# A hybrid decoder block: row preparation of the second half moved into earlier units, last unit's low parts moved forward

**Profile.** How to read it: one execution, slowest core, us unless ns; L and a number is a source line. 1 busy time by engine, 2 the same in 40 slices (tenths; PEclk the granted TensorE clock), 3 DMA queues, 4 the chain that set the end, 5 groups by cost and what they waited for, 6 DMA issues and landing times.

```text
span 1930.5 us, 22429 instructions
## 1 busy us (share of the span) xinstructions
PE 1878.8 (97%) x8338; PEld 1548.4 (80%) x8338; DVE 1097.6 (57%) x1269; ACT 811.7 (42%) x940; POOL 1141.8 (59%) x426
## 2 busy tenths in 40 slices
PE   6999899989999999999999899999999999999998
PEld 5888688868788788888888688888888888888886
DVE  6788896999555654545454744444543124433435
ACT  6365864775464533333333533333333232222234
POOL 2477486955652566656664655555555666766663
PEclk9999999999999999999999999999999999999999
DMA  6113223262869353353344623332342765555455
GB/s 188 49 55 105 82 66 109 66 223 72 279 202 287 112 150 109 120 174 114 120 128 139 211 88 103 116 102 87 103 134 105 272 246 196 196 196 193 178 196 218
DMA packets 240944, 284.19 MB, mean 147 GB/s; under 512 B 12094, under 2 KB 166206, under 8 KB 240362
## 3 DMA queue, kind: packets, MB, share of 16 engines
q1 hardware_dynamic: 240874, 283.25, 44.3%
HBM read 200.89 MB, written 82.31 MB: 147 GB/s over the span
## 4 chain that ended last, share of the span: by engine, by line
PE 84%; POOL 5%; DVE 4%; issue 2%; ACT 2%; DMA 2%; SPq 0%; POOLq 0%; DVEq 0%; ACTq 0%
PE ps L2097 20%; PE ps L2098 20%; PE ps L2099 20%; PE acc L2097 7%; PE acc L2099 7%; PE acc L2098 7%; DVE a_lo L1839 1%; PE ps L2122 1%; DVE t_sum L1863 1%; POOL w_lo L790 1%; DMA w_raw<-in_w_in 0%; DVE acc L1789 0%; POOL f_lo L1002 0%; PE ps L2254 0%; POOL glu L813 0%
## 5 line engine op out<-in xcount | busy, mean ns | idle before, releaser
L918 POOL TENSOR_TENSOR t_lo<-t_sum,t_hi 128x2048 fp32r<-128x2048 f32 x44 | 205.6, 4673 | 167.1 <-ACT t_hi L1351 167.1
L912 POOL TENSOR_TENSOR b_lo<-m_raw,b_hi 128x1536 fp32r<-128x1536 f32 x44 | 157.1, 3570 | 183.3 <-ACT b_hi L1346 119.9
L1002 POOL TENSOR_TENSOR f_lo<-f_raw,f_hi 128x2048 fp32r<-128x2048 f32 (+1 forms) x42 | 179.9, 4283 | 132.2 <-ACT f_hi L1500 127.8
L2097 PE MATMUL ps<-h_hi,w_hi 128*128 128x512 f32 x512 | 202.2, 395 | 0.7 <-POOL w_lo L790 0.7
L2098 PE MATMUL ps<-h_lo,w_hi 128*128 128x512 f32 x512 | 200.3, 391 | 0.0
L2099 PE MATMUL ps<-h_hi,w_lo 128*128 128x512 f32 x512 | 200.2, 391 | 0.0
L1863 DVE TENSOR_TENSOR t_sum<-m_raw 128x512 f32<-128x512 f32 x88 | 140.9, 1621 | 99.1 <-PE acc L2099 90.8
L1500 ACT CAST f_hi<-f_raw 128x2048 fp32r<-128x2048 f32 (+1 forms) x42 | 74.3, 1769 | 267.1 <-PE ps L2099 172.0
L2097 PE MATMUL ps<-wd_hi,f_hi 128*128 128x512 f32 x462 | 180.0, 390 | 1.4 <-POOL wd_lo L1009 1.4
L2098 PE MATMUL ps<-wd_lo,f_hi 128*128 128x512 f32 x462 | 179.9, 389 | 0.0
L2099 PE MATMUL ps<-wd_hi,f_lo 128*128 128x512 f32 x462 | 179.9, 389 | 0.0
(11 more groups left out here) (246 smaller groups left out, 4689.1 us busy)
## 6 DMA issues: line engine op xcount, KB each, us to landing
f_raw<-f_scr SPq DMA_DIRECT2D x35, 1024.0 KB, 4.9
wd_raw<-in_w_down SPq DMA_DIRECT2D x60, 512.0 KB, 6.6
f_scr<-fs SPq DMA_DIRECT2D x110, 256.0 KB, 2.1
m_raw<-in_w_gate SPq DMA_DIRECT2D x88, 256.0 KB, 4.0
m_raw<-in_w_up SPq DMA_DIRECT2D x88, 256.0 KB, 5.1
w_raw<-in_w_in SPq DMA_DIRECT2D x32, 512.0 KB, 5.4
f_scr<-gt SPq DMA_DIRECT2D x44, 256.0 KB, 2.0
xt<-in_x SPq DMA_DIRECT2D x16, 512.0 KB, 6.1
```

The source lines that it names most:

```text
L912: g.tensor_tensor(b_lo[b][:, :, :, :], m_raw[b][:, 0:3], f32(b_hi[b][:, :, :, :]), ALU.subtract).then_inc(s_mlo, 1)
L918: g.tensor_tensor(t_lo[b][:, :, :, :], t_sum[b][:, :, :, :], f32(t_hi[b][:, :, :, :]), ALU.subtract).then_inc(s_mlo, 1)
L1002: g.tensor_tensor(f_lo[j % 3][:, 0:n], f_raw[j % 2][:, 0:n], f32(f_hi[j % 3][:, 0:n]), ALU.subtract).then_inc(s_dlo, 1)
L2097: pe.matmul(bank, lhs[0](c), rhs[0](c), start=first, stop=False, skip_group_check=more)
```

**Starting point.**

| | before |
|---|---|
| median of 3 runs | 1930.99 us (1927.78 to 1932.85) |
| profiled execution, time / span | 1932.37 us / 1930.5 us |
| TensorE busy | 1878.8 us (97%) |
| VectorE busy | 1097.6 us (57%) |
| ScalarE busy | 811.7 us (42%) |
| GpSimd busy | 1141.8 us (59%) |
| chain that ended last | TensorE 84%, GpSimd 5%, VectorE 4% |

**Reference program.**

```
h    = rmsnorm(x);  x_lru, g_lru, v_cm, g_cm = split(h @ w_in)        # 1024 x 2048
c    = conv4(x_lru);  r, i = sigmoid(block_diag(c))
y_lru = scan(a(r), sqrt(1 - a^2) * i * c) * gelu(g_lru)
d    = conv31(v_cm * sigmoid(g_cm));  y_cm = silu(layernorm(d))
x    = x + concat(rmsnorm(y_lru), rmsnorm(y_cm)) @ w_out
x    = x + (silu(rmsnorm(x) @ w_gate) * (rmsnorm(x) @ w_up)) @ w_down
out  = rmsnorm(x)
```

**Modification.** Six of the second half's eight row tiles (8 to 13) are loaded, measured and scaled in units 1 and 2 (from zero), three in each, in slots of their own; tiles 14 and 15 follow in unit 3. The turns start three chunks sooner, and the high parts are put between the steps of unit 3's evacuation. In the last unit the first two wo_lo stand at place 12 with c_lo between them, the others, the centring, the scan and the first row at 13 to 15. GpSimd waits for all wo_lo before the input of the scan. Behind the last unit some norm steps change places.

```diff
-        xt = [... enumerate((168, 172, 176, 160, 164))]
+        xt = [... enumerate((168, 172, 176, 160, 164, 200, 208, 212))]
...
-        W_OUT_AT = (15, 15, SPLIT_AT, SPLIT_AT)          # SPLIT_AT = 16, CONV_END = 25
+        W_OUT_AT = (12, 12, 13, 13)
-        CENTRE_AT_LAST, ROW_AT = SPLIT_AT, (SPLIT_AT, CONV_END)
-        X_NORM_AT = (7, 8, 9, 10, 12, 13, 14, 15)
-        X_LO_AT = (9, 10, 11, 12, 14, 15, 16, 17)
-        SHORT_AT, C_LOW_AT = 12, 14
-        SCAN_AT_LAST = SPLIT_AT
+        CENTRE_AT_LAST, ROW_AT = 13, (15, CONV_END)
+        X_EARLY = {NJ - 3: range(TPH, TPH + 3), NJ - 2: range(TPH + 3, NT - 2)}
+        X_NORM_AT = {NT - 2: 13, NT - 1: 14}
+        X_LO_AT = (10, 11, 12, 14, 15, 16, 17, 19)
+        SHORT_AT = 12
+        SCAN_AT_LAST = 14
-        TURN_FIRST = {(1, 0, 0): 0, (1, 0, 4): 1, (1, 1, 0): 2, (1, 1, 4): 3}
+        TURN_FIRST = {(0, 1, 5): 0, (1, 0, 3): 1, (1, 0, 7): 2, (1, 1, 3): 3}
-        TURN_REST = {(0, 0, 1): 4, (0, 0, 5): 5, (0, 1, 1): 6, (0, 1, 5): 7}
+        TURN_REST = {(0, 0, 0): 4, (0, 0, 4): 5, (0, 1, 0): 6, (0, 1, 4): 7}
...
 (GpSimd, last unit)
                     y_lo_part(0)
+                    pool.wait_ge(s_wlo, PPAIRS + WOQ)
...
 (GpSimd, behind the units)
             gated_input(UNITS - 1)
+            decay(UNITS - 1)
             fold(1, "var")
+            decay_square(UNITS - 1)
             pool.wait_ge(s_yst[0], 16 * UNITS // 2)
             y_lo_part(2)
-            decay(UNITS - 1)
-            decay_square(UNITS - 1)
...
 (ScalarE, unit 3)
-                if u == NJ - 1:
-                    for g in range(TPH, TPH + 3):
-                        x_std(g)
-                evacuate(u, 0, False)
-                if u == NJ - 1:
-                    x_hi(TPH); x_std(TPH + 3); x_hi(TPH + 1); x_std(TPH + 4)
-                    x_hi(TPH + 2); x_hi(TPH + 3); x_std(TPH + 5)
+                evacuate(u, 0, False, range(TPH, TPH + 1) if u == NJ - 1 else ())
                 if u >= 1:
                     two_minus(u - 1)
-                evacuate(u, 1, False)
+                if u == NJ - 1:
+                    x_hi(TPH + 1); x_std(NT - 2); x_hi(TPH + 2); x_std(NT - 1)
+                evacuate(u, 1, False, range(TPH + 3, TPH + 6) if u == NJ - 1 else ())
...
 (ScalarE, end of units 1 and 2)
+                if u in X_EARLY:
+                    for g in X_EARLY[u]:
+                        x_std(g)
...
 (ScalarE, last unit)
                     w_out_hi(0)
                     c_split(u)
+                    w_out_hi(1)
                     norm_rms_cm(0, 6)
-                    w_out_hi(1)
+                    w_out_hi(2)
+                    w_out_hi(3)
...
 (VectorE)
+                if u in X_EARLY and place == CONV_END:
+                    for g in X_EARLY[u]:
+                        x_norm(g)
...
-                if place == C_LOW_AT:
-                    c_low(u)
                 for n in range(WOQ):
                     if place == W_OUT_AT[n]:
                         w_out_lo(n)
+                        if n == 0:
+                            c_low(u)
...
+            scan(UNITS - 1)
             norm_scale(1)
-            scan(UNITS - 1)
```

More of the change, by code:

```diff
@@ L140, in hybrid_block @@
         y_lo = [at(f"y_lo{n}", [P, KD, P], F32R, o * KIB) for n, o in enumerate((96, 124, 156, 164, 180, 132))]
-        xt = [at(f"xt{s}", [P, D], F32, o * KIB) for s, o in enumerate((168, 172, 176, 160, 164))]
+        xt = [at(f"xt{s}", [P, D], F32, o * KIB) for s, o in enumerate((168, 172, 176, 160, 164, 200, 208, 212))]
         gw_raw = at("gw_raw", [P, NJ, 2, P], F32, 180 * KIB)
@@ L380, in xb @@
         def xb(g):
-            return g if g < 5 else g - 5 if g < TPH else g % 3
+            return g if g < 5 else g - 5 if g < TPH else (0, 1, 2, 5, 6, 7, 0, 1)[g - TPH]
         def x_loaded(g):
             b = xb(g)
-            return (s_x[b], 16 * sum(xb(o) == b for o in range(g + 1))) if b < 3 else (s_xr[b - 1], 16)
+            if b >= 3:
+                return ((s_xr[2], 16), (s_xr[3], 16), (s_xr[0], 32), (s_xr[1], 16), (s_xr[0], 32))[b - 3]
+            return s_x[b], 16 * sum(xb(o) == b for o in range(g + 1))
         def aux_x(g):
@@ L558, in _ @@
             for u in range(UNITS):
+                if u in X_EARLY:
+                    for g in X_EARLY[u]:
+                        load_x(g)
                 if u == NJ - 1:
                     load_raw(2 * u + 4)
-                    for g in range(TPH + 3, NT):
+                    for g in range(NT - 2, NT):
                         load_x(g)
@@ L579, in _ @@
                     load_raw(2 * u + 5)
-                if u == NJ - 2:
-                    for g in range(TPH, TPH + 3):
-                        load_x(g)
                 if 1 <= u < UNITS - 1:
@@ L1105, in norm_swish, with evacuate @@
                 a.activation(nsq[m][:, :, :], nd[m][:, :, :], ACT.Square).then_inc(s_sq2, 1)
-            def evacuate(u, st, first):
+            def evacuate(u, st, first, between=()):
                 s = u % 2
@@ L1121, in evacuate @@
                     a.copy(xl[:, PAD4 + st * TILE:PAD4 + (st + 1) * TILE], ps[2 * st]).then_inc(s_free[2 * st], 1)
+                    if between:
+                        x_hi(between[0])
                     if st == NS - 1:
@@ L1125, in evacuate @@
                             short_product(u, 1)
+                            if between:
+                                x_hi(between[1])
                             short_product(u, 2)
+                            if between:
+                                x_hi(between[2])
                         else:
@@ L1264, in _ @@
                     gate_functions(u - 1)
-                if u == NJ - 1:
-                    for g in range(TPH, TPH + 3):
-                        x_std(g)
                 if u == N0 + 2:
                     norm_swish(0)
-                evacuate(u, 0, False)
-                if u == NJ - 1:
[L1273 to L1279, removed]
+                evacuate(u, 0, False, range(TPH, TPH + 1) if u == NJ - 1 else ())
                 if u >= 1:
                     two_minus(u - 1)
-                evacuate(u, 1, False)
+                if u == NJ - 1:
+                    x_hi(TPH + 1)
+                    x_std(NT - 2)
+                    x_hi(TPH + 2)
+                    x_std(NT - 1)
+                evacuate(u, 1, False, range(TPH + 3, TPH + 6) if u == NJ - 1 else ())
                 if u < UNITS - 1:
@@ L1285, in _ @@
                 if u == NJ - 1:
[L1286 to L1290, removed]
                     x_hi(TPH + 6)
+                    x_hi(TPH + 7)
                 if u == UNITS - 1:
@@ L1294, in _ @@
                     c_split(u)
+                    w_out_hi(1)
                     norm_rms_cm(0, 6)
-                    w_out_hi(1)
+                    w_out_hi(2)
+                    w_out_hi(3)
                 if u >= 1:
                     root(u - 1)
-                if u == NJ - 1:
-                    x_hi(TPH + 7)
                 if 2 * u + 3 < PPAIRS:
@@ L1310, in _ @@
                     norm_rms_lru(0, 6)
-            w_out_hi(2)
-            w_out_hi(3)
             gates(UNITS - 1, range(1))
@@ L1316, in _ @@
             squares_lru(1)
-            squares_cm(1)
             gates(UNITS - 1, range(1, NS))
             gate_functions(UNITS - 1)
+            squares_cm(1)
+            two_minus(UNITS - 1)
             y_split(2)
             y_split(3)
-            two_minus(UNITS - 1)
             def h2_copy(w):
@@ L1353, in _ @@
             row_std(0)
+            root(UNITS - 1)
             norm_rms_lru(1, 7)
             norm_std(1, 6)
-            root(UNITS - 1)
             for w in range(NT):
@@ L1695, in add_row @@
                     dve.wait_ge(s_rms, w // 4 + 1)
-                dve.wait_ge(s_xr[w % 4], 16 * (w // 4 + 1 + (w % 4 >= 2)))
+                dve.wait_ge(s_xr[w % 4], 16 * (w // 4 + 1 + (2, 1, 1, 1)[w % 4]))
                 line = row[w % 4]
@@ L1730, in beside @@
                     for g in range(TPH):
-                        if place == X_NORM_AT[g]:
-                            x_norm(TPH + g)
                         if place == X_LO_AT[g]:
                             x_lo(TPH + g)
+                        if X_NORM_AT.get(TPH + g) == place:
+                            x_norm(TPH + g)
                 if place == CENTRE_AT and u == N0:
```

**Forecast.** TensorE was taken to bound this half of the kernel, its products back to back except in two places. Gains of 7.5 + 3 = 10.5 us, less 1 us, gave 1930.99 - 9.5 = 1921.5 us, range 1915 to 1928.

**Outcome.** New time over old: 0.9946, so faster.

The changed kernel takes 1919.76 us (median of 4 runs, 1918.93 to 1920.56) against 1931.18 us of the kernel before measured beside it (4 runs, 1927.78 to 1932.85): a ratio of 0.9946, 95% interval 0.9934 to 0.9958, or 11.4 us less. The forecast was 1921.5 us.

A forecast was written before the change was run, and what follows sets the result against it.

The forecast's parts named there:

- The hand-over: Between the row halves, 198 to 240 us: gain about 6.5 of 8.3 us idle plus about 1 us of clock.
- about 2 us of waits: Between the row halves: some 2 us of short waits stay, as VectorE still has eight low parts and two scalings.
- The place that was forecast for the largest: Largest of some 2 us of short waits: where the second half's first pair waits for the fourth low part.
- The first gain: The gain between the row halves moves everything behind it; no other engine is ahead of TensorE between 240 and 298 us.
- The start of the output projection: TensorE idles 5.32 us for wo_lo, clock 0.80; VectorE then sets the pace, so only about 3 us stay won.
- VectorE's own time: At the output projection's start: VectorE works without a break, four low parts take twice 6.97 us.
- Less 1 us for reordered norms: Behind the start of the output projection: reordered norms take 1 us off the 10.5 us gain.
- The strongest way to the other side: Early row work delays gating of units two and three, low parts chain turns, half clock: 1938 us; slower: 0.06.

The follow-up runs named there:

- the row part alone: Kernel before plus everything of the change up to unit 3, the last unit and what follows as before: 1923.68 us, ratio 0.9957.
- the last-unit part alone: Kernel before plus only the changes in and behind the last unit, second-half rows as before: 1928.41 us, ratio 0.9988.

**Why the prediction was right.**

**The main cause.** The change is faster because six of the second half's eight row tiles no longer pass through ScalarE's measuring and VectorE's scaling while TensorE changes from one half of the rows to the other. TensorE's idle time in that stretch fell from 8.3 to 2.9 us and its granted clock rose from 0.96 to 1.00; the last input product was done 7.7 us sooner. With the row part alone the kernel took 1923.7 us, 8.3 us faster than before; with the measuring and scaling put back and the rest of the change kept it took 1936.3 us, a ratio to the kernel before of 1.0024 against 0.9946 for the whole change. (Probably not all of that distance is the measuring's price, since the sooner turns, which were kept, then come ahead of their rows.) Put back one at a time, the old turn places (1919.5 us) and the old order of evacuation and high parts (1920.1 us) make no difference that can be measured. So neither the new places nor the new order is needed alone for the gain, and the early rows are; both put back together were not tried, nor early measuring without early scaling.

**The hand-over, 7.5 us forecast, 7.7 us measured.** The forecast said that ScalarE measured rows between its other work, that VectorE had room for three scalings before unit 3, and that about 2 us of waits would stay. VectorE's idle time there fell from 6.80 to 2.20 us and its unit started 0.2 us later. The mechanism was right, but that the total is met to 0.2 us is partly luck, for its two terms missed in opposite directions. About 6.5 us were forecast from idle time and 1 us from the clock; idle time gave 8.26 - 2.94 = 5.3 us, and the other 2.4 us are work that ran faster: behind the wait of 4.25 us, products took up to 0.77 us in the kernel before, and behind the waits of the changed kernel none took more than 0.48 us. The waits that stayed are 2.94 us in two places, before the second and the sixth turn. The place that was forecast for the largest, where the second half's first pair waits for the fourth low part, has none; the larger one (1.65 us) stands four chunks later in that pair, before the sixth turn, which waits for the fifth low part. That low part was late because of a scaling ahead of it on VectorE, which took 3.49 us instead of 1.28 while a GpSimd operation ran beside it. VectorE's timeline of the changed kernel there, and then GpSimd's:

```profile
212.80 1.28 DVE L1563 SCALAR_TENSOR_TENSOR xt<-xt,rstd,g_row 128x1024 f32<-128x1024 f32 x1
...
216.70 3.49 DVE L1563 SCALAR_TENSOR_TENSOR xt<-xt,rstd,g_row 128x1024 f32<-128x1024 f32 x1
...
221.43 1.28 DVE L1571 TENSOR_TENSOR h_lo<-ps,h_hi 128x512 fp32r<-128x512 f32 x2
```

```profile
216.71 2.40 POOL L845 TENSOR_TENSOR cv<-cv,prod 128x1024 f32<-128x1024 f32 x1 [8.41 <-ACT prod L1174]
```

**The first gain moved everything behind it.** The forecast took this from the absence of another engine ahead of TensorE between 240 and 298 us. The stretch from 241 to 404 us holds 0.7 us of idle time before and after, so it held.

**The start of the output projection, 3 us forecast, 3.8 us measured** (11.5 us ahead at its first product, 7.7 us before it). That VectorE sets the pace was right: TensorE's wait for wo_lo (5.3 us) is gone, and a wait of 2.05 us for the first row has come. That wait costs less than it seems, for 14 products at half clock, which took 0.57 to 0.77 us each behind the wait of before, have gone with it: at the norm sums behind the second row tile the lead is still 11.6 us. The term that was mis-sized is VectorE's own time, with the low parts taken as twice 6.97 us. They take 10.82 us, mostly because GpSimd now waits until they are through: without that wait the last four alone took 9.09 us instead of 4.86, and the kernel took 1922.7 us. GpSimd's work then falls beside other operations. The scan grows from 2.34 to 3.57 us beside work that the wait moved there; c_lo grows from 1.22 to 2.28 us, without GpSimd's wait too, because it now stands right beside two GpSimd operations that come ahead of the wait:

```profile
414.55 2.25 POOL L872 TENSOR_TENSOR y_lo<-y_raw,y_hi 128x512 fp32r<-128x512 f32 x1 [4.30 <-DVE cv L1714]
416.76 2.24 POOL L873 TENSOR_TENSOR y_lo<-nd,y_hi 128x512 fp32r<-128x512 f32 x1
...
431.03 2.41 POOL L876 TENSOR_TENSOR y_lo<-y_raw,y_hi 128x1024 fp32r<-128x1024 f32 x1
```

Together low parts, c_lo and scan take 16.67 us instead of 17.51. The 3.8 us are those of one pair of executions: with the last-unit part alone the kernel took 1928.4 us, 2.3 us faster than before by the ratio, so the times put this gain somewhat under the forecast and the trace somewhat above it.

**"Less 1 us for reordered norms" had the right size and the wrong reason, and was repaid.** Between 449 and 508 us the lead does fall from 11.6 to 10.6 us. But the norm sums and means at 449 us take 4.85 + 2.05 us after and 3.62 + 1.89 us before: they run at half clock for longer (the clock falls to a mean of 0.77 in 450 to 452 us, while the norm sums still run, and before it is 1.00 up to 464 us, when they are through). So it is clock that is lost there. The row part alone, in which the norms keep their old order, loses as much over the same stretch: its lead falls from 460.53 - 452.50 = 8.0 us at the first of these norm sums to 518.76 - 511.81 = 7.0 us at the later ones. No run shows that the new order costs anything. At 508 us both kernels wait 2.4 us for GpSimd's norm sum, and the clock falls behind the wait. It comes back sooner after the change. Windows of ten microseconds around that wait (columns as in the windows of the result), of the kernel before:

```profile
516.00:526.00 10.00, 7.58 (x25) 6.02 (x25) 6.73 (x4) 0.95 (x2) 9.84 (x5) 0.66 0.80 258
```

and after:

```profile
506.00:516.00 10.00, 7.82 (x36) 6.58 (x37) 7.29 (x4) 2.62 (x5) 9.84 (x5) 0.83 0.81 258
```

The same wait costs a stretch at half clock (1.2 instead of 2.4 GHz) that makes the mean 0.66 in the one and 0.83 in the other, and the lead grows to 12.2 us. No edit of the change aims at this, and it can go the other way in the next kernel.

**The strongest way to the other side did not come.** It named late gating, chained low parts and half clock. The early row work delayed unit 3 on VectorE by 0.2 us only. Such waits and the half clock came in the run with the measuring put back in unit 3 (clock 0.88, three waits of about 4 us), at 1936.3 us, and not in the runs with the rows measured early.

**What to carry to other kernels.**

At a hand-over, where TensorE needs a chain over three engines for every tile, look for links that depend only on the input, here measuring and scaling of rows, and run them units ahead in the idle time that the trace shows on their engines. That was worth far more than the fine places of the turns. When VectorE sets the pace, look also at what GpSimd runs beside it: one wait that held GpSimd back until eight low parts were through saved VectorE 3 us there (low parts and scan 14.4 us, 17.4 us without the wait; the kernel's times, 1919.8 and 1922.7 us, have overlapping intervals). A gap that closes can come back in part at the next engine in line, here 2 us of 5.3 as a wait for the first row, so size such a gain by the slack of that engine and not by the gap.

**What the runs showed of the hardware.**

VectorE operations with both inputs in SBUF took 1.1 to 2.2 us longer where a GpSimd operation ran beside them: wo_lo 1.27 to 3.39 us, the scan 2.34 to 3.57 us, the scaling 1.28 to 3.49 us, c_lo 1.22 to 2.28 us. In these rows they look as if they took turns. The scaling started together with a GpSimd operation, which kept its 2.40 us and ended at 219.11 us; the scaling ended at 220.19 us, 1.08 us later, against 1.28 us alone. The scan and c_lo, too, ended 2.14 and 1.08 us behind the GpSimd operation that they met, a little less than they take alone. So the growth is about what is left of the GpSimd operation. A GpSimd operation that starts while such a VectorE operation runs grows as well, from 2.4 to between 2.7 and 2.9 us, and from 1.28 to 2.25 us for the half-size y_lo at 414.55 us. The convolution's steps, which read one input from PSUM, keep their pace of one in 0.66 us beside GpSimd. The Trainium skill, page "SBUF — State Buffer", section "Who interferes with whom", says that a VectorE instruction with two SBUF inputs contends with a GpSimd instruction that reads SBUF, and that one with at most one such input, outside the 2-port perf modes, does not. These runs agree: 2.1 us more per overlap in the four wo_lo (9.09 - 4.86 = 4.23 us for two overlaps), and nothing for the convolution.

TensorE's clock can fall while the profile shows it busy without a gap. In the changed kernel it goes to 0.50 from 414 us on, behind norm sums of one column each that began at 411 us, TensorE's busy share being full. Its windows there (length, busy, clock, DMA share, GB/s):

```profile
412.00:414.00 2.00, 2.00 (x18) 0.89 0.52 154
414.00:416.00 2.00, 2.00 (x9) 0.50 0.00 0
```

What makes it fall is not shown: in the run with the old order of evacuation and high parts the same norm sums ran in 3.63 us instead of 4.51 and the clock stayed at its upper level. The fall cost almost nothing here, since VectorE's low parts set the start of the next work: the first output product came 11.7 us behind the start of those norm sums, and 11.6 us in that other run, where TensorE waited 1.96 us for c_lo and 0.81 us for wo_lo instead.
